# The last six modulation groups move from QKV into the stick-breaking attention

### What is the reference?

```python
c_act = jax.nn.silu(c)
for layer in range(DEPTH):
    mod = c_act @ ada_w[layer] + ada_b[layer]
    shift1, scale1, gate1, shift2, scale2, gate2 = jnp.split(mod[:, None, :], 6, axis=-1)
    h = rms_norm(x, norm_mix[layer]) * (1.0 + scale1) + shift1
    ...
        y = mixer_stick_breaking(h, w_qkv[j], q_norm[j], k_norm[j], w_out_c[j])
    x = x + gate1 * y
    h = rms_norm(x, norm_mlp[layer]) * (1.0 + scale2) + shift2
    x = x + gate2 * (jnp.square(jax.nn.relu(h @ mlp_w1[layer])) @ mlp_w2[layer])

def mixer_stick_breaking(h, w_qkv, q_norm, k_norm, w_out):
    qkv = (h @ w_qkv).reshape(B, S, 3, SB_HEADS, SB_HEAD_DIM)
    q = rms_norm(qkv[:, :, 0], q_norm)
    k = rms_norm(qkv[:, :, 1], k_norm)
    v = qkv[:, :, 2]
    ...
    return o @ w_out
```

```python
z = jnp.einsum('bhqd,bhkd->bhqk', qb, kb) * scale
log_beta = jax.nn.log_sigmoid(z)
log_one_minus = jnp.where(mask, log_beta - z, 0.0)
later = lax.cumsum(log_one_minus, axis=3, reverse=True) - log_one_minus
w = jnp.where(mask, jnp.exp(log_beta + later), 0.0)
outs.append(jnp.einsum('bhqk,bhkd->bhqd', w, vb))
```

### What was edited?

The loads of group 18 are issued behind weight chunk 62 (the first of the output projection) and those of groups 19 to 23 behind chunk 63. TensorE runs group 18 + n in attention step 2n, between the scores of that step's head and the transposes of an earlier one, and its columns in step 2n + 1. ScalarE copies the rows in step 2n. The rows go to PSUM bank 4 in place of 7 and the columns to bank 5 in place of 6. VectorE adds the bias in step 11 in place of before the attention.

```diff
--- before.py
+++ after.py
@@ -281,14 +281,14 @@
                 act.wait_ge(*ada_col.at(g - 4))
             act.activation(ada_rows[:, g % 4, :], bank(row_bank, P), ACT.Copy).then_inc(*ada_row.mark(g))
 
-        def pe_columns(g):
+        def pe_columns(g, column_bank=6):
             pe.wait_ge(*ada_row.at(g))
-            pe.matmul(PS[:, 6 * 512 + 4 * g:6 * 512 + 4 * g + 4], ada_rows[:, g % 4, :], ident[:, 0:97:32],
+            pe.matmul(PS[:, column_bank * 512 + 4 * g:column_bank * 512 + 4 * g + 4], ada_rows[:, g % 4, :], ident[:, 0:97:32],
                       start=True, stop=True, skip_group_check=True).then_inc(*ada_col.mark(g))
 
-        def vec_mod_add(a0, a1):
+        def vec_mod_add(a0, a1, column_bank=6):
             vec.wait_ge(*ada_col.at(a1 // 4 - 1))
-            vec.tensor_tensor(mod[:, a0:a1], bank(6)[:, a0:a1], par["ada_b"][:, a0:a1],
+            vec.tensor_tensor(mod[:, a0:a1], bank(column_bank)[:, a0:a1], par["ada_b"][:, a0:a1],
                               ALU.add).then_inc(*vec_mod.mark(a1))
             vec.wait_ge(*vec_mod.last())
 
@@ -1539,7 +1539,7 @@
             sp.dma_start(par["c"], p["params"][:, 0:KT]).then_inc(par_here, 16)
             groups = {Q_OUT0 + 1: list(range(4, 12))}
             groups |= {Q_MLP0 + 3 + 4 * n: [12 + n] for n in range(6)}
-            groups |= {Q_QK + 2 * n: [18 + n] for n in range(6)}
+            groups |= {Q_OUT1: [18], Q_OUT1 + 1: list(range(19, 24))}
             for g in range(START_GROUPS):
                 sync_group(g)
                 if g % 2:
@@ -1581,9 +1581,10 @@
             act_mlp_program(0, groups=12)
             act.wait_ge(*vec_norm.at(2, "gain"))
             act_norm_program(2, *NORMS[2])
-            act_copies(Q_QK, 8, qk1, groups=18)
-            act_copies(Q_V1, 4, vt1, token_major=True, groups=22)
-            act_stick({12: act_ssm_load, 13: act_ssm_steps, 17: act_ssm_rotations})
+            act_copies(Q_QK, 8, qk1)
+            act_copies(Q_V1, 4, vt1, token_major=True)
+            side = {2 * n: (lambda n=n: act_rows(18 + n, 4)) for n in range(6)}
+            act_stick(side | {12: act_ssm_load, 13: act_ssm_steps, 17: act_ssm_rotations})
             preps(act_prep, Q_OUT1, 4)
             act.wait_ge(*vec_norm.at(3, "gain"))
             act_norm_program(3, *NORMS[3])
@@ -1641,8 +1642,7 @@
             vec_gain(2, par["norm_mix"][:, KT:2 * KT], mod[:, UNITS + 8:UNITS + 16])
             vec_norm_program(2, *NORMS[2])
             preps(vec_prep, Q_QK, 12)
-            vec_mod_add(72, 96)
-            vec_stick({15: vec_ssm_angles})
+            vec_stick({11: lambda: vec_mod_add(72, 96, 5), 15: vec_ssm_angles})
             vec_residual(Q_OUT1, 4, gate1b)
             vec_gain(3, par["norm_mlp"][:, KT:2 * KT], mod[:, UNITS + 32:UNITS + 40])
             vec_norm_program(3, *NORMS[3])
@@ -1680,9 +1680,10 @@
             pe_norm_program(1)
             pe_mlp(0, groups=12)
             pe_norm_program(2)
-            pe_gemm(Q_QK, 8, act_out, groups=18, norm=2)
-            pe_gemm(Q_V1, 4, act_out, token_major=True, groups=22)
-            pe_stick({})
+            pe_gemm(Q_QK, 8, act_out, norm=2)
+            pe_gemm(Q_V1, 4, act_out, token_major=True)
+            pe_stick({2 * n + t: (lambda n=n, t=t: pe_columns(18 + n, 5) if t else pe_group(18 + n, 4))
+                      for n in range(6) for t in range(2)})
             pe_gemm(Q_OUT1, 4, vec_out)
             pe_norm_program(3)
             pe_mlp(1, between=pe_ssm_taps)
```

### Where does the old version spend its time?

How to read it: one execution, slowest core, us unless ns; L and a number is a source line. 1 busy time by engine, 2 the same in 40 slices (tenths; PEclk the granted TensorE clock), 3 DMA queues, 4 the chain that set the end, 5 groups by cost and what they waited for, 6 DMA issues and landing times.

```text
span 1741.7 us, 27437 instructions
## 1 busy us (share of the span) xinstructions
PE 1504.5 (86%) x12096; PEld 1392.3 (80%) x12096; DVE 947.2 (54%) x1138; ACT 619.5 (36%) x903; POOL 217.0 (12%) x189
## 2 busy tenths in 40 slices
PE   5977589999698687787999777899997899989996
PEld 4976479999696347777999657799985887889996
DVE  3347554545535756999564355555554432455554
ACT  3440243434333234322244104444434432344442
POOL 2000000000000008999620000000000000000000
PEclk7998799999898558898799888999997975999998
DMA  7557246764384012233265003355551420235541
GB/s 292 176 212 280 84 155 232 259 256 179 147 322 171 0 51 97 97 121 121 73 212 187 8 1 121 113 179 192 179 184 50 168 75 0 82 117 189 186 178 73
DMA packets 53815, 253.44 MB, mean 146 GB/s; under 512 B 4096, under 2 KB 4480, under 8 KB 29504
## 3 DMA queue, kind: packets, MB, share of 16 engines
q1 hardware_dynamic: 52272, 245.39, 39.1%
q10 hardware_dynamic: 864, 4.47, 0.7%
q0 software_dynamic: 560, 1.84, 0.4%
HBM read 248.79 MB, written 1.05 MB: 143 GB/s over the span
## 4 chain that ended last, share of the span: by engine, by line
PE 74%; DVE 17%; DMA 4%; ACT 3%; issue 1%; SPq 1%; ACTq 0%; DVEq 0%; POOL 0%
PE PS L335 35%; PE PS L470 19%; DVE w_lo L315 5%; PE PS L333 3%; PE PS L446 2%; PE PS L273 2%; PE PS L1400 2%; DVE arena L870 2%; DVE mlp_lo L528 1%; PE PS L1142 1%; PE PS L748 1%; DVE x_scaled L422 1%; DMA ada_stage<-in_ada 1%; PE PS L1042 1%; DVE mlp_relu L524 1%; PE PS L1407 1%
## 5 line engine op out<-in xcount | busy, mean ns | idle before, releaser
L335 PE MATMUL PS<-act_hi,w_hi 128*128 128x256 f32 x1792 | 529.4, 295 | 99.4 <-DVE w_lo L315 25.1
L315 DVE TENSOR_TENSOR w_lo<-w_stage,w_hi 128x1024 fp32r<-128x1024 f32 x372 | 500.3, 1386 | 180.6 <-ACT w_hi L308 180.1
L335 PE MATMUL PS<-act_lo,w_hi 128*128 128x256 f32 x1792 | 523.0, 292 | 0.0
L335 PE MATMUL PS<-act_hi,w_lo 128*128 128x256 f32 x1792 | 522.3, 291 | 0.0
L335 PEld LDWEIGHTS PS<-act_hi,w_hi 128*128 128x128 f32 x1792 | 360.7, 201 | 109.6 <-issue 38.0
L308 ACT ACTIVATE w_hi<-w_stage 128x1024 fp32r<-128x1024 f32 x372 | 371.5, 1048 | 61.4 <-PE PS L335 40.2
L335 PEld LDWEIGHTS PS<-act_lo,w_hi 128*128 128x128 f32 x1792 | 360.9, 201 | 0.0
L335 PEld LDWEIGHTS PS<-act_hi,w_lo 128*128 128x128 f32 x1792 | 360.3, 201 | 0.0
L470 PE MATMUL PS<-mlp_hi,w_hi 128*128 128x256 f32 x1024 | 289.2, 282 | 13.9 <-DVE w_lo L315 7.9
L470 PE MATMUL PS<-mlp_lo,w_hi 128*128 128x256 f32 x1024 | 288.3, 282 | 0.0
L470 PE MATMUL PS<-mlp_hi,w_lo 128*128 128x256 f32 x1024 | 288.1, 281 | 0.0
(11 more groups left out here) (284 smaller groups left out, 1583.9 us busy)
## 6 DMA issues: line engine op xcount, KB each, us to landing
w_stage<-in_w SPq DMA_DIRECT2D x186, 1024.0 KB, 4.8
ada_stage<-in_ada SPq DMA_DIRECT2D x27, 1024.0 KB, 8.0
x_scaled<-in_ada SPq DMA_DIRECT2D x13, 1024.0 KB, 8.5
arena<-in_ada SPq DMA_DIRECT2D x8, 1024.0 KB, 14.9
arena<-in_ssm_in ACTq DMA_DIRECT2D x1, 2048.0 KB, 9.1
x_res<-in_x ACTq DMA_DIRECT2D x1, 1024.0 KB, 6.4
out<-x_scaled ACTq DMA_DIRECT2D x1, 1024.0 KB, 3.9
x_scaled<-ada_stage POOLq DMA_DIRECT2D x1, 448.0 KB, 3.4
```

The lines of the kernel that those rows point to most:

```text
L315: vec.tensor_tensor(wlo[s][:, c], stage[s][:, c], whi[s][:, c].bitcast(F32), ALU.subtract).then_inc(*w_lo.mark(q, h))
L335: m = pe.matmul(o, w[:, k, c], a[:, k, :], start=first, stop=last)
```

### How fast was the old version?

| | before |
|---|---|
| time, median of 3 runs | 1747.36 us (1745.07 to 1755.98) |
| profiled execution, its own time | 1743.1 us |
| its span | 1741.7 us |
| mean granted TensorE clock | 0.884 |
| TensorE matmul busy | 1504.5 us (86%) |
| TensorE weight load busy | 1392.3 us (80%) |
| VectorE busy | 947.2 us (54%) |
| ScalarE busy | 619.5 us (36%) |
| chain that ended last: TensorE, VectorE, DMA | 74%, 17%, 4% |

### What did the forecast say?

TensorE was taken to set the pace in QKV and be busy throughout the attention at half clock. The sum -11.3 + 22.6 - 4 - 10, about -3 us, took 1747.4 to 1745 us, range 1731 to 1757 us.

### What happened to the run time?

The changed kernel takes 1729.05 us (median of 8 runs, 1704.95 to 1738.39) against 1747.15 us of the kernel before (8 runs, 1743.78 to 1755.98). The medians are 18.1 us apart, a ratio of 0.990, or 1.0% faster. The forecast was 1745 us with a range of 1731 to 1757 us.

A forecast was written before the change was run, and what follows sets the result against it.

The forecast's parts named there:

- At half the clock a group should take twice as long, 3.8 us, so six would add 22.6 us: Attention: TensorE busy throughout at granted clock 0.50, so the six moved groups, 3.8 us each, add 22.6 us.
- Two things give part of it back: Attention: idle TensorE in the first steps hides about 4 us; groups releasing the clock give about 10 us, 1.7 us each.
- Six remove 11.3 us: QKV: TensorE sets the pace at 2.4 GHz, so taking out six groups of 1.88 us saves 11.3 us; columns not counted.
- The case named for the slower side: Attention: clock stays at 0.50 through all twelve steps, only the idle 4 us comes back; about 1755 us.
- The one named on the other side: Attention: clock held high from the second group on, groups cost 11 us and odd steps shorten; about 1732 us.

### Why was the prediction wrong?

The forecast was about 3 us of gain: 11.3 us taken out of QKV, 22.6 us added to the attention by the groups at half the clock, and 4 + 10 us given back there, 4 because the first steps leave TensorE idle and 10 because the groups may release the clock for a while. The measured gain is 18.1 us between the medians. The signs of the terms were right, and none of the sizes; the loads and columns of the groups in the attention, about 3.8 us, had no term.

**The main cause of the gain** is that QKV gets shorter by 15.4 us (87.3 to 71.9 us, and 72.0 us in a second profile), while the attention takes the same work in and gets no longer: 66.2 and 66.5 us against 69.5 us. Together that is 18.7 us. The attention can do this because the groups' matmuls release TensorE's clock there. With the groups left out of the kernel altogether the attention stayed at 1.2 GHz and took 68.3 us, longer than with them. With their matmuls but without their loads it took 63.9 us. With the groups left in QKV and six blocks of useless matmuls put into the attention it went from 69.5 to 63.1 us, and the kernel became faster (1735.96 against 1748.1 us).

**"At half the clock a group should take twice as long, 3.8 us, so six would add 22.6 us": the step that failed.** Only the first of the six ran partly at the low clock, 3.03 us on the chain of waits. The other five took about 1.9 us each, 12.5 us in all. The profile of the kernel before had hints at this: in the output projection that follows the attention, the clock rose within the first chunk (0.50 from 657 to 659 us, 0.88 from 659 to 663 us), and in QKV it had stayed at 1.00 through the groups. The release of the clock was priced as the exception and was the rule. The Trainium skill states, in "TensorE: Matmul & The Clock Gate", section "What's actually happening", that "the default state is throttled, and activity releases the throttle"; the traces agree, with 0.50 through 68.3 us of attention without the groups and 1.00 from the first group on with them.

**"Two things give part of it back", 4 and 10 us: too small.** The first twelve of the attention's 19 steps, up to the loads of the next parameters, took 43.6 us before (586.03 to 629.63) and 37.35 us with the six useless blocks. Those blocks are 13.0 us of the 37.35 us (3.57 us the first, 1.89 us each of the others), which leaves 24.3 us for the steps themselves. So the steps got shorter by 19.3 us, where 14 us were assumed; no run tells the two effects apart. In the changed kernel the same twelve steps are 40.65 us. Without the groups' loads they were 38.04 us, so that the loads are 2.6 us; the groups are 12.5 us, and if the steps are 24.3 us as above, 1.2 us are left for the columns and the bias at the end. The remaining 25.5 us of the stage (25.9 us before) hardly moved: there are no groups behind step 11, and a 9 us load of parameters stands on the chain.

**"Six remove 11.3 us" from QKV: right in kind, 4.1 us too small.** The forecast counted the groups' own matmuls, 1.88 us each, and nothing else. In the kernel before, two chunks of 48 matmuls with a group and its columns took 13.81 us (489.05 to 502.86), and in the changed kernel two chunks take 11.52 us (42.71 us for 356 matmuls, times 96). On the chain before:

```profile
489.05 5.95 PE PS L335 x48
...
502.86 5.95 PE PS L335 x48
```

and in the changed kernel:

```profile
469.98 42.71 PE PS L335 x356
```

That is 2.29 us a group, or 13.7 us for six: 0.12 us of it are columns, 0.29 us longer chunks around them. The last 1.8 us are a wait for a weight chunk that shared the queue with group loads: taking only the twelve loads out of the kernel before shortened QKV from 87.3 to 85.5 us. The columns had been left out of the sum as equal in both places; they are 0.12 us a group on the chain in QKV and 0.31 us in the attention.

**The case named for the slower side,** a clock that stays at 0.50 with a time of 1755 us, did not come. The one named on the other side, a clock held high from the second group on with 1732 us, is what happened. That 1729 us is close to it is in part luck: its 11.3 us for QKV were 4.1 us too small, the loads in the attention were not in it, and the stages outside the change vary by more than the 3 us. The failure was in the weight between the two cases.

**What lies outside the two changed stages.** The first profile of the changed kernel is 25.8 us shorter than that of before, more than the medians say. In it the forgetting attention, a later stage near the end, took 72.7 us in place of 89.6 us, over 700 us after the last changed instruction. The same kernel profiled again had 89.6 us there, and the kernel without the groups 72.7 us.

The other way, 10.7 us were lost in both profiles of the changed kernel between the start of the output projection and the S5 taps in the MLP (193.6 against 182.9 us). Of them 10.1 us are one loop of eight VectorE operations in the norm. On the chain of the changed kernel it is

```profile
674.91 17.42 DVE act_lo L435 x8
```

and on that of the kernel before

```profile
690.78 7.32 DVE act_lo L435 x8
```

GpSimd worked beside it in both, and the order in which they met differs. In the changed kernel GpSimd's operations with two inputs began at 674.37, ahead of VectorE's loop,

```profile
674.37 2.33 POOL L965 TENSOR_TENSOR arena<-arena,ada_stage 128x1024 f32<-128x1024 f32 x1
676.66 2.11 POOL L965 TENSOR_TENSOR ada_stage<-arena,ada_stage 128x1024 f32<-128x1024 f32 x1
```

and each of the eight VectorE operations then took 2.15 to 2.57 us. Before, GpSimd came to them at 693.49, when VectorE had begun six of its eight:

```profile
690.00 3.42 POOL L1010 TENSOR_SCALAR arena<-arena,small 128x1024 f32<-128x1024 f32 x1
693.49 2.24 POOL L965 TENSOR_TENSOR arena<-arena,ada_stage 128x1024 f32<-128x1024 f32 x1
```

VectorE's loop of before in two stretches, which part its first six operations from its last two (length, busy us and count of this loop on VectorE, then granted clock, DMA share and GB/s):

```profile
690.60:693.86 3.26, 3.16 (x6) 0.51 0.00 0
693.94:698.10 4.16, 4.15 (x2) 0.50 0.00 0
```

The last two took 2.15 us each, and those ahead of them 0.47 us, but for the first (1.26 us). The Trainium skill, in "SBUF — State Buffer", section "SBUF: two separate sides", says that VectorE's operations with two SBUF inputs and GpSimd's that read SBUF contend for a shared pair of ports, which whichever starts first holds for the whole instruction. The 2.15 us of a VectorE operation beside a GpSimd operation of 2.0 to 2.4 us agree with that.

The long loop is not bound to the moved groups: it took 17.42 us with the groups left out altogether, 15.74 us with each group cut in two, and 15.75 us with the groups still in QKV but without their loads; it took 7.31 us with the groups moved but without their loads, and with the useless blocks. So it was long in four of the five profiles with QKV free of groups, and in one of the three with them in it. In all eight profiles the operations of this loop that began while GpSimd ran its two-input ones are the long ones, but no run moved one engine's work against the other's to show it alone.

**Open.** None of the 8, 19 and 19 runs of the kernel before was under 1736 us, and 4 of the 12 of the changed one were under 1719 us. One of these four was profiled, and it is the one with the short forgetting attention. So the change may well make that more frequent, and a part of the gain in the runs would then be this; two profiles can't tell. Nor can they tell whether the change makes the long loop in the norm more frequent.

### What carries over to other kernels?

A stage in which TensorE is busy all the time with thin matmuls at half the clock has room that its busy share doesn't show: dense matmuls from elsewhere can be moved in, and if they release the clock they pay for themselves, as the six useless blocks did here (13.0 us of them made the steps around them 19.3 us shorter). Price such a move at both levels of the clock, and look in the trace for how soon the clock rose after the last comparable burst. Put the bursts early and in one piece, which one profile speaks for. Take the gain at the place that is left from whole periods (two chunks with and without the work), not from the moved instructions' own durations, and don't read a transfer's length on the chain as idle time: one of 7.77 us stood there, TensorE's two waits for loads were 2.1 us together, and taking the loads away gained 2.3 us.

### What did the runs show of the hardware that was not expected?

- Leaving work out made a stage slower: the attention took 68.3 us without the six groups, 66.2 us with them and 63.9 us with their matmuls but without their loads. TensorE counted as busy for all of 41 us in the first of these and stood at 1.2 GHz throughout.
- How the dense work is cut mattered: bursts of 32 matmuls in every other step released the clock 4 to 6 us after the first scores (four profiles), halves of 16 in every step after 18 us (one profile).
- A VectorE operation of 0.47 us took 2.15 us while GpSimd ran operations with two inputs, and a loop of eight 7.3, 15.7 or 17.4 us by how many of them fell beside those.
- A stage far from any change took one of several lengths with the same instructions: the forgetting attention 89.6, 75.8 or 72.7 us, by how long the clock stood at 1.2 GHz in it (71.7, 41.0 or 34.1 us). A single profile's stage should not be credited to a change before a second one shows it.
